# A fourth buffer for the recent cached keys, a branch tile in the sample loop, and a later wait ahead of the output projection

### What does this kernel compute?

```python
h_m, ... = mlstm_branch(z, ...)                      # mLSTM mixer
h_n, win_new = nsa_sample(q, kv, gates, cache_kv, layer, page_table, win_buf, w_cmp, b_cmp)
#   nsa_sample, per sequence: softmax over compressed blocks, over the selected pages
#   (cache_kv) and over the window (win_buf = cache_win_kv), each gated, summed
x = x + (g[..., :D_MODEL] * (h_m @ w_bm) + g[..., D_MODEL:] * (h_n @ w_bn)) @ w_out
x = x + moe(rmsnorm(x, n2), w_r, b_r, w_gu, b_gu, w_dn, b_dn)   # 32 experts, 4 per token
```

### What does the change do?

The window gets a fourth buffer, so that window b is loaded when the values of b-4 are done, right behind the pages of the same b, and window 3 before the loop. The first branch tile (f = 0, `hmT @ w_branch_m`) is taken out of `tail` and done in three pieces in the last turn of the sample loop, into bank 6. The output projection waits for 7 of the 8 gated tiles at its start, and for the last ahead of its eighth matmul. Two semaphores become one.

```diff
-        win = [sb(f"sa_winkv{p}", [128, WIN // 128, 256]) for p in range(3)]
+        win = [sb(f"sa_winkv{p}", [128, WIN // 128, 256]) for p in range(4)]
...
+            load_win(3)
             load_branch_weights(sp, m, a, 0)
-            for b in range(3, NB):
-                sp.wait_ge(s_pv, b - 2)
-                if b + 1 < NB:
-                    load_slc(b + 1)
+            for b in range(4, NB):
+                sp.wait_ge(s_pv, b - 3)
+                load_slc(b)
                 load_win(b)
...
+            def branch(k0, k1):
+                if k0 == 0:
+                    pe.wait_ge(m.s_wb[0], 48)
+                    pe.wait_ge(s_exw, NB)
+                for k in range(k0, k1):
+                    pe.matmul(m.bank[6][:, 0:NTOK], branch_view(m.ring[0])[:, 0, k, 0:128], m.hmT[:, k, :], start=(k == 0), stop=(k == KD - 1))
...
                 if b + 1 < NB:
                     keys(b + 1)
+                if b + 1 == NB:
+                    branch(0, 3)
                 if b > 0:
                     values(b - 1)
             weights(NB - 1)
+            branch(3, 6)
             values(NB - 1)
+            branch(6, KD)
...
                 for i, h in enumerate((m.hmT, m.hnT)):
+                    if f == 0 and i == 0:
+                        continue
...
-            pe.wait_ge(s_ev, KD)
+            pe.wait_ge(s_ev, KD - 1)
...
                     for k in range(KD):
+                        if (t, h, k) == (0, 0, KD - 1):
+                            pe.wait_ge(s_ev, KD)
...
-                link.go(dve.tensor_tensor(mT[:, f, :], m.bank[f % 2][:, 0:NTOK], m.zf[:, 16 + f, :], ALU.mult))
+                link.go(dve.tensor_tensor(mT[:, f, :], m.bank[f % 2 if f else 6][:, 0:NTOK], m.zf[:, 16 + f, :], ALU.mult))
```

More of the change, by code:

```diff
@@ L1265, in attend_sample @@
     sem = m.sem
-    s_win, s_bf, s_q = [sem(f"sa_win{p}") for p in range(3)], sem("sa_bf16"), sem("sa_q")
+    s_win, s_q = [sem(f"sa_win{p}") for p in range(4)], sem("sa_q_and_bf16")
     s_tr, s_ea, s_ed = sem("sa_T"), sem("sa_ev_act"), sem("sa_ev_dve")
@@ L1308, in load_win @@
             def load_win(b):
-                sp.dma_start(win[b % 3][:, :, :], a.cache_win_kv[0, b].rearrange("(w r) k g d -> r w (k g d)", r=128)).then_inc(s_win[b % 3], 16)
+                sp.dma_start(win[b % 4][:, :, :], a.cache_win_kv[0, b].rearrange("(w r) k g d -> r w (k g d)", r=128)).then_inc(s_win[b % 4], 16)
             def load_slc(b):
@@ L1373, in keys @@
                     elif f == 2:
-                        pe.wait_ge(s_win[b % 3], 16 * (b // 3) + 16)
+                        pe.wait_ge(s_win[b % 4], 16 * (b // 4) + 16)
                     for j in range(4):
-                        src = m.stage[b % 4][:, f * 4 + j, 0:128] if f < 2 else win[b % 3][:, j, 0:128]
+                        src = m.stage[b % 4][:, f * 4 + j, 0:128] if f < 2 else win[b % 4][:, j, 0:128]
                         last = pe.transpose(bank[:, j * 128:(j + 1) * 128], src, m.ident[:, :])
@@ L1422, in values @@
                 parts = [(m.stage[b % 4][:, o, 128:256], pt[:, o, :]) for o in range(8)]
-                parts += [(win[b % 3][:, o, 128:256], pt[:, 8 + o, :]) for o in range(4)]
+                parts += [(win[b % 4][:, o, 128:256], pt[:, 8 + o, :]) for o in range(4)]
                 parts += [(m.kv[0:64, 2, 384:512], pt[0:64, 12, :]), (m.kv[0:64, 2, 640:768], pt[0:64, 13, :]),
@@ L1456, in _ @@
             pe.matmul(m.bank[5][:, :], m.peer[:, :], pc[:, :, :].rearrange("p b n -> p (b n)"), start=True, stop=True).then_inc(s_imp, 1)
-            pe.wait_ge(s_bf, 2)
+            pe.wait_ge(s_q, 3)
             scores(0)
@@ L1596, in _ @@
                             m.zf[:, 32:40, SEQ:].rearrange("p u (b t) -> p u b t", t=TS)).then_inc(s_q, 1)
-            dve.tensor_copy(idb[:, :], m.ident[:, :]).then_inc(s_bf, 1)
-            dve.tensor_copy(wmask[:, :], m.win_mask[:, 0:TS]).then_inc(s_bf, 1)
+            dve.tensor_copy(idb[:, :], m.ident[:, :]).then_inc(s_q, 1)
+            dve.tensor_copy(wmask[:, :], m.win_mask[:, 0:TS]).then_inc(s_q, 1)
             for t in (ck, cvT, pc):
```

### Where does the old version spend its time?

One profiled execution on the slowest core, in us unless ns is written; L12 is line 12 of the kernel. 1 busy time (PEld: TensorE's weight loads), 2 busy tenths in 40 slices (PEclk: granted clock), 3 DMA queues, 4 the chain that ended last, 5 costly groups with the idle time before them and its releaser, 6 DMA issues.

```text
span 1602.1 us, 22042 instructions
## 1 busy us (share of the span) xinstructions
PE 1509.5 (94%) x8565; PEld 710.9 (44%) x8565; DVE 545.5 (34%) x1184; ACT 316.6 (20%) x711; POOL 53.0 (3%) x121
## 2 busy tenths in 40 slices
PE   8999998999988999999999999999999999999996
PEld 5447555666865675333333333333333333333332
DVE  4511333344455332532323232332232322322323
ACT  2301221244335400311111111111111111111112
POOL 5410000000000000000000000000000000000000
PEclk9999999899999999999999999999999999999998
DMA  9933356152454496599999999999999999999995
GB/s 339 395 123 106 121 181 132 54 168 119 145 158 158 111 306 273 207 368 426 425 428 428 427 428 429 427 428 428 427 428 428 427 428 428 427 429 427 427 429 221
DMA packets 99713, 507.33 MB, mean 317 GB/s; under 512 B 19127, under 2 KB 57387, under 8 KB 73897
## 3 DMA queue, kind: packets, MB, share of 16 engines
q1 hardware_dynamic: 95522, 482.78, 75.8%
q0 software_dynamic: 4080, 23.73, 3.9%
q10 hardware_dynamic: 54, 0.05, 0.0%
HBM read 499.38 MB, written 28.06 MB: 329 GB/s over the span
## 4 chain that ended last, share of the span: by engine, by line
PE 33%; DMA 29%; DVE 3%; issue 1%; ACT 0%; DVEq 0%; SPq 0%
DMA wring<-w_gu 25%; PE bank L2117 14%; PE bank L2158 8%; DMA zf<-w_gu 4%; PE bank L1969 4%; PE bank L1978 2%; PE bank L2059 1%; PE bank L1954 1%; DVE zf L2490 1%; DVE zf L2488 1%; DVE zf L2486 1%; PE bank L1987 0%; PE bank L1950 0%; PE bank L2092 0%; PE bank L2086 0%
## 5 line engine op out<-in xcount | busy, mean ns | idle before, releaser
L2117 PE MATMUL bank<-wring,zf 128*64 128x512 f32 x1600 | 360.5, 596 | 25.2 <-DMA wring<-w_gu 24.8
L2117 PEld LDWEIGHTS bank<-wring,zf 128*64 128x64 f32 x1600 | 108.8, 136 | 250.4 <-issue 192.4
L2470 DVE SCALAR_TENSOR_TENSOR x<-bank,wt,x 128x512 f32<-128x512 f32 x155 | 104.9, 744 | 196.5 <-PE bank L2059 196.5
L2158 PE MATMUL bank<-wring,zf 128*64 128x512 f32 x768 | 170.1, 595 | 0.7
L2201 ACT ACTIVATE zf<-bank 128x512 f32<-128x512 f32 (+1 forms) x133 | 75.8, 594 | 316.1 <-PE bank L2158 214.8
L2117 PE MATMUL bank<-zf 128*64 128x512 f32 x448 | 100.8, 596 | 6.2 <-DMA zf<-w_gu 6.2
L2476 DVE TENSOR_TENSOR zf<-bank,zf 128x512 f32<-128x512 f32 x32 | 22.1, 692 | 224.5 <-ACT zf L2201 224.5
L2158 PEld LDWEIGHTS bank<-wring,zf 128*64 128x64 f32 x768 | 53.3, 137 | 98.9 <-issue 97.0
L954 PE MATMUL bank<-uT,w_slots 128*128 128x320 f32 x256 | 80.3, 462 | 1.2 <-ACT zf L1087 1.2
L1969 PE MATMUL bank<-zf,wring 128*128 128x320 f32 x256 | 69.1, 433 | 0.9 <-PEq L1279 0.9
L2059 PE MATMUL bank<-zf,eqw 64*128 64x512 bf16 x558 | 69.3, 380 | 0.0
(11 more groups left out here) (528 smaller groups left out, 1686.6 us busy)
## 6 DMA issues: line engine op xcount, KB each, us to landing
wring<-w_gu SPq DMA_DIRECT2D x100, 2048.0 KB, 32.6
wring<-w_dn SPq DMA_DIRECT2D x48, 2048.0 KB, 34.5
zf<-w_gu SPq DMA_DIRECT2D x28, 2048.0 KB, 32.8
zf<-w_dn SPq DMA_DIRECT2D x16, 2048.0 KB, 34.3
w_slots<-w_in SPq DMA_DIRECT2D x11, 2048.0 KB, 9.1
kv_linear<-cache_kv POOLq DMA_DIRECT2D x64, 256.0 KB, 5.3
kv_stage<-kv_linear SPq DMA_DIRECT2D x16, 1024.0 KB, 9.2
w_slots<-w_in SPq DMA_DIRECT2D x4, 1024.0 KB, 7.8
```

Source lines behind the costliest of these rows:

```text
L2117: last = pe.matmul(half(2 + gu, h), xe[:, k % 4, k // 4, :], m.ring[slot(k // 2)][:, o:o + H], start=False, stop=(k == KD - 1))
L2158: last = pe.matmul(half(4, h), atT[:, k % 4, k // 4, :], m.ring[slot(4 + k // 4)][:, o:o + H], start=(k == 0), stop=(k == 7))
L2470: dve.scalar_tensor_tensor(part(r), m.bank[SCATTER_BANKS[r]][:, :], wt[:, r // 2, bass.ds(i - 1, 1)], part(r), ALU.mult, ALU.add).then_inc ...
```

### How fast was the old version?

| what | value |
|---|---|
| device time, median of 3 (range) | 1607.19 us (1605.06 to 1610.12) |
| profiled execution: own time, span | 1603.71 us, 1602.1 us |
| mean granted TensorE clock | 0.989 |
| busy share TensorE, VectorE, ScalarE | 94%, 34%, 20% |
| DMA, mean over the span | 317 GB/s |
| sample loop and its preparation, 450 to 545 us | TensorE busy 80.57 of 95.00 us, DMA 106 GB/s |
| branch products, 545 to 614 us | TensorE busy 68.80 of 69.00 us, DMA 301 GB/s, share 1.00 |
| output projection and router, 614 to 665 us | TensorE busy 48.25 of 51.00 us, DMA 190 GB/s |
| loads of `w_branch_n`, issue to landing, median | 12.3 us |

### What was predicted before the run?

The expert weights' stream was taken to set the end, shifting earlier with the gain. The terms 7.9 + 3.5 - 2.5 + 1.7 = 10.6 us less gave 1597 us, 8 times in 10 between 1592 and 1602.

### What happened to the run time?

The edit saved 0.62% of the run time.

The changed kernel takes 1597.62 us (median of 12 runs, 1588.79 to 1602.39), the kernel before, measured beside it, 1607.16 us (1602.25 to 1612.55). The ratio is 0.9938, with a 95% interval of 0.9922 to 0.9955, so about 10 us less (7 to 12.5). The profiled execution has a span of 1595.7 us and a mean granted clock of 0.985.

The account below looks back on a forecast made before the run.

Parts of the forecast that it names:

- The windows' term: Sample loop: with four buffers 6.3 us of TensorE window waits and about 1.6 us of slow clock go, 7.9 us.
- The branch tile: Branch stage to loop's end: 4.4 us moves into TensorE's waits, some 0.9 us stays on the path, gain 3.5 us.
- The new wait for the second branch weights: Behind the barrier: second weight buffer needed after about 13 us, not 17.3, so TensorE waits about 2.5 us more.
- The projection's wait: Ahead of the output projection: the 1.7 us wait is covered by seven matmuls of about 0.43 us.
- The expert stream: Kernel's end: expert weights, 403 MB at 427 GB/s in about 943 us, start and end earlier by the same gain.

### Why was the prediction right, and where its terms were off?

The forecast was 1597 us, 10.6 us less; measured were 1597.62 us and about 10 us less (7 to 12.5).

**Main cause.** Most of the gain comes from TensorE no longer waiting for the cached window. With the fourth buffer alone the sample loop took 56.9 us from its first page load to the barrier, and the kernel before 63.1 and 65.2 us in two traces; timed, the buffer alone took 7.9 us off (4.3 to 11.4). The waits did not turn up elsewhere: those for evictions stayed at 2.4 us. A window asked for one turn earlier is there in time. In the kernel before, the first window load of the loop took 6.5 us to land, and TensorE waited 1.3 us for it. In the changed kernel the first window load of the loop took 6.5 us as well, and TensorE used the window 7.3 us after it had landed.

**The windows' term (7.9 us) was that of one execution.** It added to 6.3 us of waits some 1.6 us at the lower clock behind the longest of them. In the trace that it was read from, TensorE stood idle for 2.8 us and the granted clock was 0.66 in the 5 us that followed. A second trace of the same kernel had a wait of 2.2 us at the same place with the clock full behind it, and 5.8 us of waits in all. By that trace the term is 6.2 us (63.1 less 56.9), by the first 8.3. With the tile in the loop and three buffers against four it is 5.1 us (63.1 less 58.0), so 7.9 us is near the upper end. The longest wait goes with the landing of its load: the window of the seventh sequence took 8.1, 7.5 and 6.4 us from issue to landing in the three traces with three buffers, and TensorE waited 2.8, 2.2 and 1.1 us for it. Why that load's landing differs between executions stays open. The Trainium skill (TensorE: Matmul & The Clock Gate, What's actually happening) knows two levels of the clock, full and half, set by how busy the engine has lately been. The traces agree in that the same three score matmuls took 1.02 us at the full clock (2.4 GHz) and 1.78 us behind the long wait.

**The branch tile (3.5 us) was right.** Predicted were 4.4 us out of the branch stage and 0.9 us left in the loop. The loop with the tile took 58.0 us and without it 56.9, so 1.1 us stayed. The branch stage lost 4.5 us in all; with the weights' wait of 1.6 us given back and the projection's 1.65 taken out, the tile's share is 4.5. No run has the tile without the projection's later wait, so these two are told apart by the list of waits alone.

**The new wait for the second branch weights (2.5 us) came, and was smaller.** The terms that the prediction gave for it, 4 us to the issue and 12.3 us to the landing, less 13 us to the use, make 3.3 us and not 2.5. In the changed kernel the last load was issued 3.4 us behind the barrier, landed after 11.1 us, and was needed at 13.2 us. So TensorE stopped 1.3 us for the weights; with their loads moved ahead of the 0.9 MB of bias loads the wait went and the branch stage was 1.6 us shorter, mainly because the last of them was then issued 2.3 us sooner. The landing time of 12.3 us was a median over loads that queue behind each other; the first to be issued land sooner: behind the barrier those of the second buffer took 9.2 and 11.1 us in the trace of the changed kernel, those of the third and fourth 13.9 to 14.8 us.

**The projection's wait (1.7 us) is covered.** The kernel before had 1.65 us of idle time there in both traces, the changed one has none.

**The expert stream passes the gain on.** From the projection's start to the end the six traces (the kernel before twice, the changed one, and three variants) have 984.8 to 987.5 us, whether the projection began at 605 or 616 us, and the stream stays at 427 GB/s from 715 to 1000 us. So the earlier start came out as an earlier end, to within the 2.7 us by which the six differ.

With the second trace of before, the parts add up to 6.2 + 3.4 - 1.6 + 1.65 = 9.7 us, close to the 9.5 us between the medians. With the windows' term of the first trace they make 11.8 us, and with the 5.1 us measured beside the tile 8.6. That the total came so near is in part luck: by the second trace a term too large by 1.7 us stood against a wait too large by 0.9 us. Timed one by one, the fourth buffer took off 7.9 us, and the tile with the projection's later wait 6.3 us (3.7 to 8.8). Together that is more than the whole change gave; the intervals are wide enough to hold both, so the shares rest on the traces.

### What carries over to other kernels?

Where a load is asked for only when its buffer comes free, and that is within one turn of its use, a further buffer can give back the whole wait, as it did here, provided that the next late thing in the turn has more slack. The list of waits shows the first, and whether new waits turn up shows the second. Work that depends on nothing late can be cut into pieces and laid into the gaps at a stage's end, but what it leaves behind in the next stage is then needed sooner, so look at which load comes first there. And a term of the sum that is seen once in one trace, as a stretch at a lower clock, is worth a second trace before it is added.

### What did the runs show of the hardware that was not expected?

The stages ahead of the change, with the same work in all six traces, reached the first page load of the loop at 479.4 to 486.4 us, as wide a spread as the windows' whole gain. Part of it goes with the granted clock between 280 and 320 us, a mean over times at its two levels, 1.2 and 2.4 GHz. The windows view there (busy us of each engine, clock, DMA share, GB/s), the kernel before, the changed one, and the kernel before in its second trace:

```profile
280.00:320.00 40.00, 38.47 (x305) 27.48 (x304) 15.36 (x35) 11.36 (x35) 0.00 (x0) 0.87 0.17 54
```

```profile
280.00:320.00 40.00, 38.13 (x273) 26.89 (x271) 11.77 (x28) 9.87 (x32) 0.00 (x0) 0.74 0.18 54
```

```profile
280.00:320.00 40.00, 38.36 (x301) 27.87 (x302) 13.94 (x32) 10.81 (x35) 0.00 (x0) 0.87 0.18 54
```

With 0.74 the changed kernel does fewer matmuls in the stretch than before with 0.87 (273 against 305). Between two loads that every trace has (`gates_scratch`, at 274 to 279 us, and the second load of `w_slots` behind it, at 340 to 347 us) the kernel before took 66.0 and 66.4 us, the changed one 70.6 and its three variants 66.0 to 69.4. Another part lies further ahead: the second trace of the kernel before was 2.6 us behind the first already at the first load of `w_cmp` (264.4 against 261.7 us). From the first window load, at 410 to 417 us, to the first page load of the loop all six traces took 69.5 us. The two traces of the kernel before are the earliest and the four of changed kernels came later, by 3.7 us in the mean. Six traces are too few to say that it is chance, and no run here isolates it. Against a lasting loss ahead of the touched stages speaks that the mean granted clock over the timed executions is 0.988 for the changed kernel and 0.988 to 0.989 for the kernel before where it was timed beside the variants. For two kernels compared by one trace each, spans mislead: here they said 6.4 us, where the touched stages said 11.7 and the timed runs about 10.
